# Staging layer two's expert weights in column halves of three shared buffers

## The edit

Layer two's four uT and four yab buffers of two whole rows each, and arena2 and arena3, become halves by column: four or eight rows of 256 columns, context or latent. The order of the list changes, and eleven buffers stand before the first latent half: two are filled behind `("bga", 1, 1)`, three behind `("bgc", 1, 2)`, six behind `("yc", 1, 1)`. The halves count on the semaphores of the old buffers. Views of staging buffers, the source and the copy are written with four runs of 256. Four parts are still filled behind `("out", l, 3)`, in both layers.

```diff
-    ["context0", "context1", "values0", "values1", "band", "norm_g"] + [f"yab{x}" for x in range(4)]
-    + ["arena2", "arena3"] + [f"uT{x}" for x in range(4)] + ["arena0", "arena1", "told0", "told1"],
+    ["uT_context0", "uT_context1", "arena_context", "context0", "context1", "values0", "values1", "yab_context0",
+     "yab_context1", "band", "norm_g", "yab_latent0", "yab_latent1", "arena_latent", "uT_latent0", "uT_latent1", "arena0",
+     "arena1", "told0", "told1"],
 ]
...
+STAGES_EARLY = [STAGES[0].index("yab0"), STAGES[1].index("yab_latent0")]
+STAGES_BEHIND = {("bga", 1, 1): range(0, 2), ("bgc", 1, 2): range(2, 5), ("yc", 0, 1): range(0, STAGES_EARLY[0]),
+                 ("yc", 1, 1): range(5, STAGES_EARLY[1])}
...
+        staging = {name: buf.rearrange("p (a b) -> p a b", a=4) for name, buf in staging.items()}
+        for s, part in enumerate(("latent", "context")):
+            half = slice(s * S_LAT, (s + 1) * S_LAT)
+            for x in range(2):
+                staging[f"uT_{part}{x}"] = uT[:, 4 * x:4 * x + 4, half]
+                staging[f"yab_{part}{x}"] = yab[:, 4 * x:4 * x + 4, half]
+            staging[f"arena_{part}"] = arena[:, 4:8, half]
...
-                if name.startswith("values"):
+                if name.startswith("uT_context"):
+                    wait_ready(sp, "mv", l, 1, TT // 2 - 1)
+                elif name == "arena_context":
+                    wait_drained(sp, "cols", l)
+                    wait_ready(sp, "PV", l, len(attention_groups(l)) - 1)
+                elif name.startswith("yab_context"):
+                    sp.wait_ge(spread_gates_ready, spread_before(l + 1))
+                elif name.startswith("values"):
...
-                elif l and name in ("arena2", "arena3"):
+                elif name == "arena_latent":
                     wait_ready(sp, "out", l, 3, token_tiles(l) // 2 - 1)
...
-                sp.dma_start(staging[name], expert_parts(l)[x][e]).then_inc(w_staged[name], 16)
-
-            def stage_early(l):
-
-                for n in range(STAGES_EARLY[l]):
-                    stage(l, n)
+                sp.dma_start(staging[name], expert_parts(l)[x][e].rearrange("p (a b) -> p a b", a=4))\
+                    .then_inc(w_staged[STAGE_SIGNAL[name]], 16)
...
-                    if key == ("yc", l, 1):
-                        stage_early(l)
+                    for n in STAGES_BEHIND.get(key, ()):
+                        stage(l, n)
                     if key == ("out", l, 3):
                         stage_first_parts(l)
...
-                        dve.wait_ge(w_staged[stage_of(l, part)], 16 * stage_fills(l, part))
+                        dve.wait_ge(w_staged[STAGE_SIGNAL[stage_of(l, part)]], 16 * stage_fills(l, part))
                         dve.wait_ge(w_used[x], before_e + blk_base[l])
                         n = index[("expert", l, x // 2)]
-                        v.tensor_copy(ring[:, n % NS, (x % 2) * D:(x % 2 + 1) * D], staging[stage_of(l, part)])\
+                        v.tensor_copy(ring[:, n % NS, (x % 2) * D:(x % 2 + 1) * D].rearrange("p (a b) -> p a b", a=4),
+                                      staging[stage_of(l, part)])\
                             .then_inc(w_loaded[x], 16)
```

More of the change, by code:

```diff
@@ L204 @@
     + [f"arena{x}" for x in range(4)] + ["told0", "told1", "rows"],
-    ["context0", "context1", "values0", "values1", "band", "norm_g"] + [f"yab{x}" for x in range(4)]
-    + ["arena2", "arena3"] + [f"uT{x}" for x in range(4)] + ["arena0", "arena1", "told0", "told1"],
-]
-STAGES_EARLY = [STAGES[layer].index("yab0") for layer in range(DEPTH)]
+    ["uT_context0", "uT_context1", "arena_context", "context0", "context1", "values0", "values1", "yab_context0",
+     "yab_context1", "band", "norm_g", "yab_latent0", "yab_latent1", "arena_latent", "uT_latent0", "uT_latent1", "arena0",
+     "arena1", "told0", "told1"],
+]
+STAGE_SIGNAL = {name: name for stages in STAGES for name in stages}
+for buffer in ("uT", "yab"):
+    for x in range(2):
+        STAGE_SIGNAL[f"{buffer}_context{x}"] = f"{buffer}{x}"
+        STAGE_SIGNAL[f"{buffer}_latent{x}"] = f"{buffer}{2 + x}"
+STAGE_SIGNAL["arena_context"], STAGE_SIGNAL["arena_latent"] = "arena2", "arena3"
+STAGES_EARLY = [STAGES[0].index("yab0"), STAGES[1].index("yab_latent0")]
+STAGES_BEHIND = {("bga", 1, 1): range(0, 2), ("bgc", 1, 2): range(2, 5), ("yc", 0, 1): range(0, STAGES_EARLY[0]),
+                 ("yc", 1, 1): range(5, STAGES_EARLY[1])}
 N_STAGED = (NE - 1) * NX
@@ L221, in stage_fills @@
         parts = N_STAGED if l < layer else n + 1
-        fills += sum(stage_of(l, x) == name for x in range(parts))
+        fills += sum(STAGE_SIGNAL[stage_of(l, x)] == STAGE_SIGNAL[name] for x in range(parts))
     return fills
@@ L529, in build @@
                    for name, buf in (("yab", yab), ("uT", uT), ("arena", arena)) for x in range(4)}
-        for x in range(2):
[L531 to L536, removed]
+        staging = {name: buf.rearrange("p (a b) -> p a b", a=4) for name, buf in staging.items()}
+        for s, part in enumerate(("latent", "context")):
+            half = slice(s * S_LAT, (s + 1) * S_LAT)
+            for x in range(2):
+                staging[f"uT_{part}{x}"] = uT[:, 4 * x:4 * x + 4, half]
+                staging[f"yab_{part}{x}"] = yab[:, 4 * x:4 * x + 4, half]
+            staging[f"arena_{part}"] = arena[:, 4:8, half]
+        for x in range(2):
+            staging[f"values{x}"] = values[:, x * D:(x + 1) * D].rearrange("p (a b) -> p a b", a=4)
+            staging[f"context{x}"] = H[:, 2 + x, :].rearrange("p (a b) -> p a b", a=4)
+            staging[f"told{x}"] = routing[:, x * D:(x + 1) * D].rearrange("p (a b) -> p a b", a=4)
+        staging["rows"] = upad[:, :, :, :].rearrange("p a b c -> p (a b c)")[:, D:2 * D]\
+            .rearrange("p (a b) -> p a b", a=4)
+        staging["band"] = band[:, :, :].rearrange("p a (b c) -> p (a b) c", b=2)
+        staging["norm_g"] = norm_g[:, :, :].rearrange("p a (b c) -> p (a b) c", b=2)
         ln_rows = mo_tok[:, :, :, :].rearrange("p a b c -> p (a b c)")
@@ L620, in build @@
         w_loaded = [sem(f"expert_part_loaded{x}") for x in range(NX)]
-        w_staged = {name: sem(f"staged_in_{name}") for name in staging}
+        w_staged = {name: sem(f"staged_in_{name}") for name in sorted(set(STAGE_SIGNAL.values()))}
         constants_reloaded = sem("constants_reloaded")
```

## What the kernel has to compute

```python
for l in range(DEPTH):                      # DEPTH = 2
    need_ctx = l < DEPTH - 1
    u, uc = h * (1 + sc1) + sh1, hc * (1 + csc1) + csh1
    y, y_ctx = token_mixer(u, uc, ..., need_ctx)
    h = layer_norm(alpha * h + g1 * y, ln1_g[l], ln1_b[l])
    u2 = h * (1 + sc2) + sh2
    ...
    f = grouped_moe(tokens, w_router, b_router, moe_w_gu[l], moe_w_dn[l])
    h = layer_norm(alpha * h + g2 * f_lat, ln2_g[l], ln2_b[l])

def grouped_moe(t, w_router, b_router, w_gu, w_dn):
    ...                                     # gates: two experts of one group per token
    for e in range(N_EXPERTS):              # 16; w_gu[e] 1024x1024, w_dn[e] 512x1024
        g_, u_ = jnp.split(t @ w_gu[e], 2, axis=-1)
        out = out + gates[:, e:e + 1] * ((jax.nn.silu(g_) * u_) @ w_dn[e])
```

## Where the time went without the edit

| | |
|---|---|
| median of 3 executions | 1691.42 us (1690.77 to 1695.8) |
| profiled execution: its time, its span | 1695.87 us, 1694.1 us |
| PE (matmul) busy | 1583.9 us, 93% of the span |
| VectorE busy | 767.9 us, 45% |
| bytes moved | 363.20 MB, mean 214 GB/s |
| DMA busy share in slices 36 to 39 of 40 | 9 tenths or more, 407, 406, 407, 408 GB/s |
| DMA busy share in slices 30 to 34 of 40 | 4, 5, 5, 6 and 5 tenths |

### One profiled run, no edit

How to read it: one execution, slowest core, us unless ns; L and a number is a source line. 1 busy time by engine, 2 the same in 40 slices (tenths; PEclk the granted TensorE clock), 3 DMA queues, 4 the chain that set the end, 5 groups by cost and what they waited for, 6 DMA issues and landing times.

```text
span 1694.1 us, 31356 instructions
## 1 busy us (share of the span) xinstructions
PE 1583.9 (93%) x12998; PEld 973.2 (57%) x12998; DVE 767.9 (45%) x1540; ACT 375.3 (22%) x898; POOL 214.9 (13%) x236
## 2 busy tenths in 40 slices
PE   6999999899999999999999985999999997999985
PEld 2454575455444458755555544767678886555542
DVE  3169724356100113643336646395543125564554
ACT  1101035544000010422222222012642002111111
POOL 0300000000000000023333320000000000443321
PEclk9999999999999999999999997999999999999997
DMA  9533656732133141699669977432214565999993
GB/s 327 170 124 102 220 173 252 238 111 77 47 118 111 38 167 57 221 407 405 235 232 403 406 304 268 150 123 78 63 32 152 189 238 208 367 407 406 407 408 133
DMA packets 173343, 363.20 MB, mean 214 GB/s; under 512 B 14033, under 2 KB 92217, under 8 KB 172691
## 3 DMA queue, kind: packets, MB, share of 16 engines
q1 hardware_dynamic: 162400, 330.43, 53.5%
q0 software_dynamic: 9888, 26.34, 4.6%
q10 hardware_dynamic: 915, 4.42, 0.6%
HBM read 355.94 MB, written 10.62 MB: 216 GB/s over the span
## 4 chain that ended last, share of the span: by engine, by line
PE 50%; issue 13%; POOL 5%; DVE 5%; ACT 2%; DMA 2%; SPq 1%; POOLq 0%; DVEq 0%; ACTq 0%
PE psum L1097 48%; POOL ys L1034 3%; POOL qkT L1017 2%; DMA uT<-in_moe_w_gu 1%; PE psum L1195 1%; SPq L919 1%; PE psum L1613 0%; DMA arena<-ys 0%; PE psum L1640 0%; POOL convT L993 0%; DVE st L2078 0%; DVE st L2079 0%; DVE H L2091 0%; DMA convT<-us,x_row 0%; DVE H L2630 0%
## 5 line engine op out<-in xcount | busy, mean ns | idle before, releaser
L1097 PE MATMUL psum<-uT,ring 128*128 128x512 f32 (+1 forms) x1440 | 495.2, 501 | 5.1 <-DVE yab L2333 2.2
L1097 PEld LDWEIGHTS psum<-uT,ring 128*128 128x128 f32 x1440 | 272.5, 191 | 214.5 <-issue 194.7
L1097 PE MATMUL psum<-ring,mo_tok 128*32 128x256 f32 x4992 | 307.1, 384 | 13.1 <-DVE ring L2607 13.0
L1097 PEld LDWEIGHTS psum<-ring,mo_tok 128*32 128x32 f32 x4992 | 152.3, 110 | 124.6 <-DVE ring L2607 25.4
L1097 PE MATMUL psum<-ring,v_tok 128*32 128x256 f32 x2496 | 152.0, 384 | 0.4 <-ACT v_tok L2006 0.4
L2223 DVE SCALAR_TENSOR_TENSOR convT<-upad,cwT,convT 128x512 f32<-128x512 f32 (+1 forms) x240 | 132.4, 614 | 2.1
L1097 PE MATMUL psum<-ring,uT 128*128 128x256 f32 (+1 forms) x576 | 113.0, 357 | 0.0
L1097 PEld LDWEIGHTS psum<-ring,v_tok 128*32 128x32 f32 x2496 | 76.1, 111 | 60.8 <-issue 16.8
L1097 PEld LDWEIGHTS psum<-ring,uT 128*128 128x128 f32 x576 | 99.3, 190 | 15.5 <-issue 4.2
L2440 DVE TENSOR_TENSOR arena<-psum,mqk 128x512 f32<-128x512 f32 (+1 forms) x16 | 8.9, 558 | 205.8 <-PE psum L1097 205.8
L2607 DVE COPY ring<-uT 128x1024 f32<-128x1024 f32 x73 | 50.4, 732 | 86.6 <-PE psum L1097 76.3
(11 more groups left out here) (346 smaller groups left out, 1546.2 us busy)
## 6 DMA issues: line engine op xcount, KB each, us to landing
ring<-in_w_in SPq DMA_DIRECT2D x104, 512.0 KB, 4.7
ring<-in_w_mod SPq DMA_DIRECT2D x96, 512.0 KB, 6.9
yab<-in_moe_w_gu SPq DMA_DIRECT2D x51, 512.0 KB
arena<-in_moe_w_gu SPq DMA_DIRECT2D x47, 512.0 KB
uT<-in_moe_w_gu SPq DMA_DIRECT2D x47, 512.0 KB
mv_tok<-in_moe_w_gu SPq DMA_DIRECT2D x26, 512.0 KB
uT<-in_moe_w_dn SPq DMA_DIRECT2D x26, 512.0 KB
mqk<-in_moe_w_gu SPq DMA_DIRECT2D x25, 512.0 KB
```

Of the source, the lines that this page charges most:

```text
L1097: return nc.tensor.matmul(dst, lhsT, rhs, start=start, stop=stop)
```

## A guess before measuring

DMA was taken to set the pace in layer two's expert stage; +7 us net for the late expert 0, early parts included, and +28 us for short runs made +35 us: 1727 us, range 1695 to 1740.

## Timing with the edit

Run time went up by 1.2%.

The changed kernel takes 1717.01 us (median of 9, 1712.72 to 1720.39) against 1696.41 us for the kernel before (median of 10, 1690.77 to 1701.1): a ratio of 1.0122, 95% interval 1.0103 to 1.0140, so about 20.6 us slower.

What follows compares the result with a forecast made beforehand.

Steps and rivals of the forecast that it cites:

- short runs: Layer two's expert stage: column halves fill in 1 KB runs, 0.34 us more a part; 83 x 0.34 = +28 us.
- late expert 0: Layer two: expert 0 waits behind uT_latent0; ten parts, 12.9 us, postponed, 5.6 fits idle DMA: +7 net, early parts included.
- DMA bounds layer two's experts: Layer two's expert stage from 1450 us: DMA sets the pace, 394 to 407 GB/s at busy share 1.0.
- Five parts filled early: Layer two's expert stage: five staged parts load earlier, behind branch weights, 1.29 us each; alone -6.4 us.
- The way to the other side: Runs priced by 4 KB source rows, expert 0's delay hidden in routing, only early parts count: 1685 us; faster given 0.07.

## Looking back

### Why the prediction was right in direction and too high in size

The main cause of the 20.6 us is the halving by column itself: a staging buffer of 256-column halves is written in runs of 1 KB, and with layer two's ten split buffers the weights come in at 374 GB/s where they came at 407. With the column halves alone, in the order and at the places of filling of the kernel before, the kernel took 1709.36 us against 1693.08: 16.3 us of loss. The second cause is expert 0, whose twelve parts now stand in an in-order queue behind a part that waits for uT. With seven parts in place of four put ahead of expert 0 in the kernel before, and nothing else changed, it took 1699.54 us against 1694.92: by the ratio (1.0036, 1.0023 to 1.0050) 6 us, by the medians 4.6. The two add up to 21 or 22 us, beside 20.6 measured.

The forecast was +35 us, 28 for the short runs and 7 for the late expert 0, which is 1.7 times what was measured. That the time itself, 1727 us, came within 10 us is helped by luck: the forecast started from 1691.42 us for the kernel before, which in more executions took 1696.41.

**DMA bounds layer two's experts: right.** In every kernel DMA has a share of 1.03 or more in the middle of this stage, and the chain of waits has a fill as its last transfer, 37 to 38 us ahead of the end. TensorE is nearly as full in the kernel before (149 of 150 us from 1450 to 1600), so the slower fills show as TensorE running dry earlier: the chain leaves it for the fills at 1556 us in place of 1628.

**Short runs, forecast at 83 x 0.34 = 28 us: right in mechanism, too dear.** This is the term that was mis-sized. The price came from a stretch of input weights at a share of 0.53 (166 GB/s), scaled to full share. In a saturated stage a short run costs less: from 1500 to 1600 us ten of twenty buffers in short runs gave 375.5 GB/s (mean of 372 and 379), and eighteen, with eight more buffers split likewise, 351.5 (352 and 351) and 1724.46 us against 1693.08. A part of 524,288 bytes so takes 1.288 us at 407 GB/s, 1.396 with half of the parts short, 1.492 with nine tenths. Dividing the rise by the portion, a short part costs 0.22 us more in both cases; 83 of them make 18 us, and 16.3 was measured. The stretch of input weights was also cut on the other side: its runs of 1 KB are the rows in memory, written to whole rows of the ring, while a staged part is whole in memory and cut where it is written. Whether the scaling by the share or this difference made the price too high, no run separates.

The Trainium skill, "DMA: Bandwidth & Descriptors", section "Why a DMA increments its semaphore by 16 and not by 1", says that one descriptor moves one contiguous run of the last dimension. This case agrees, if a packet of the profile stands for one descriptor: 34,560 packets more, just three for each partition of 90 parts. The same page, section "Why small descriptors are slow (HBM only)", gives, as one of two costs, a fixed cost of about three cycles for each packet beside one cycle for 32 bytes; by it, an estimate, four packets of 1 KB take 140 cycles where one of 4 KB takes 131, 7% more. The runs agree in sign only: 0.22 us on 1.288 is 17%.

**Five parts filled early, forecast at -6.4 us and counted in the net: not borne out.** With expert 0 in time they are worth nothing that can be seen. With layer two's six early parts put off by 64 us, from 1307 to 1371 us, the kernel before took 1695.02 us against 1694.92 (ratio 0.9986 to 1.0014), where 1.29 us a part would have made 7.7; and a kernel with column halves, early fills and expert 0 in time took 1709.99 us, beside 1709.36 with the halves alone. Until the first copy into the ring at about 1443.5 us no more than twenty staging buffers and expert 0 can be filled, and the kernel before has issued all of these by 1440.1 us. A part that comes sooner only adds idle DMA between 1425 and 1440 us: with early fills and expert 0 in time, the share there fell from 0.75 to 0.46. What is loaded when the first buffer comes free is limited there by buffers, not by DMA. In the changed kernel itself, where expert 0 is late, the twenty buffers are issued only by 1448.8 us, one us ahead of the first copy. There the early parts may have shortened the delay; no run takes them out of that kernel.

**The late expert 0, forecast at 12.9 us less 5.6 that idle DMA takes up: close in size, at least partly by luck.** The net of 7 us stands beside the 4 to 8 us of the late expert 0 alone. When expert 0 was put back in time in the changed kernel, its trace was 6.6 us shorter from layer two's last transposes of H on, just ahead of the experts, and its loss against the kernel before fell from 20.6 to 16.9 us. But the 12.9 us are ten parts, counted with the five early ones taken off. Without these it is fifteen parts, 19.3 us, less 5.6 is 14 us. The run with the late expert 0 alone put off twelve parts, 15.5 us, so some 7 to 11 us of them went into idle DMA in place of 5.6. A gain that no run shows and too little room in idle DMA offset each other.

**The way to the other side (runs priced by their source rows, the delay hidden, 1685 us with the early parts alone): not borne out in any of its three parts.** The rows in memory stayed whole at 4 KB and the packets rose all the same, the delay showed, and no run shows a gain of the early fills.

Not tried: whether the price of a short run lies on the reading or the writing side, the changed kernel without its early fills, and a kernel with early fills of whole rows in more buffers.

### What to carry to other kernels

- A buffer cut by column is written in shorter runs, and in a stage that DMA bounds each byte pays for it on every refill, not only on the first filling that the cut was meant for. Count the packets of both pages: equal bytes with more packets is the sign.
- Prefetching into a fixed set of buffers pays only if they are not all full by the time of the first reuse anyway. Compare the issue of the last first filling with that of the first second filling.
- In an in-order queue, a transfer that waits for late data must not stand ahead of transfers that could start now.

### What the runs showed of the hardware

The rate fell in step with the portion of 1 KB packets while the engines' share stayed at full (1.03, 1.06 and 1.08): from 1500 to 1600 us 407 GB/s with none of the staged parts in short runs, 375.5 with half, 351.5 with nine tenths. As an estimate from this, 0.22 us x 16 engines / 384 more packets a part is about 9 ns of one DMA engine for each packet more. A busy share of 1.06 to 1.08 is therefore no sign that the bytes come at the best rate.
